# A three-stage layer in float32 parts: blocks of h moved by 64 bytes, ScalarE's copies first in a chunk, own PSUM banks for the plain chunks

### What does this kernel compute?

```python
def swiglu_ffn(h, w_in, w_out):              # h: 512 x 1024, d_ff = 2816
    gu = h @ w_in
    g, u = jnp.split(gu, 2, axis=-1)
    return (jax.nn.silu(g) * u) @ w_out

def reference(x, ...):
    x = x + 0.5 * swiglu_ffn(rms_norm(x, ffn1_norm), ffn1_w_in, ffn1_w_out)
    h = rms_norm(x, mix_norm)
    ...                                      # attention and recurrence on h
    x = x + concat([y_attn, y_rnn]) @ w_out_proj
    x = x + 0.5 * swiglu_ffn(rms_norm(x, ffn2_norm), ffn2_w_in, ffn2_w_out)
    return x
```

### What does the change do?

- `t_hi`, `t_lo` (the blocks of h), `x` and `raw` move to addresses 64 bytes off the multiples of 512 bytes on which the blocks of the weights lie; `act_hi`, `act_lo` and `h_hi`, `h_lo` stay on such multiples. To make room, `rows` shares a place with other tiles; its load moves to the second group of output chunks of the first network, and small work on it goes to that group's steps.
- `wino_step`: ScalarE copies Q6 before it negates the next chunk's weights (`minus_highs`, the base of an accumulating transfer), and Q1 before it makes `act_hi`; VectorE takes Q6 and Q5 before other work.
- The four plain chunks of a network each have two banks of their own (`PLAIN_BANKS`) where two chunks shared them, so a plain chunk's matmuls no longer wait for a product; the last of them waits for the root, which reads bank 6.
- `plain_step` is written out for each chunk: the blocks of h for pairs 0 and 1 are summed before chunk 0's step (in the first network ahead of the reciprocal of the root, in the second behind it), those of 2 and 3 in chunk 1, and splits lie in chunks 0 to 2; the weights of chunk 3 are split in step 0. In the second network the sum of squares is multiplied within chunk 0. `sq_sum` is cleared later.

```diff
@@ -167,43 +166,43 @@
...
-        x = region("x", [P, KT * SEQ], F32, tile_at(0))
-        raw = region("raw", [P, 2 * SLOT], F32, tile_at(8))
-        w_hi = region("w_hi", [P, 2 * SLOT], F32R, tile_at(16))
-        ws_hi = region("ws_hi", [P, 2 * BLOCK], F32R, tile_at(24))
-        ws_lo = region("ws_lo", [P, 2 * BLOCK], F32R, tile_at(26))
-        w_lo = region("w_lo", [P, 2 * SLOT], F32R, tile_at(28))
-        t_hi = region("t_hi", [P, 2 * KT * SEQ], F32R, tile_at(36))
-        t_lo = region("t_lo", [P, 2 * KT * SEQ], F32R, tile_at(52))
-        h_hi = region("h_hi", [P, KT * SEQ], F32R, tile_at(36))
-        h_lo = region("h_lo", [P, KT * SEQ], F32R, tile_at(44))
-        base = tile_at(52)
-        act_at = 68
-        act_hi = region("act_hi", [P, GROUP[1] * SEQ], F32R, tile_at(act_at))
-        act_lo = [region(f"act_lo{g}", [P, GROUP[g] * SEQ], F32R, tile_at(act_at + (14, 12)[g])) for g in range(2)]
-        pairbuf = [region(f"pairbuf{b}", [P, 4 * SEQ], F32, tile_at(act_at + (10, 6)[b])) for b in range(2)]
+        w_hi = region("w_hi", [P, 2 * SLOT], F32R, tile_at(0))
+        ws_hi = region("ws_hi", [P, 2 * BLOCK], F32R, tile_at(8))
+        ws_lo = region("ws_lo", [P, 2 * BLOCK], F32R, tile_at(10))
+        w_lo = region("w_lo", [P, 2 * SLOT], F32R, tile_at(12))
+        ACT_AT, T_LO_AT, T_HI_AT, X_AT, RAW_AT, T_SHIFT = 20, 50, 66, 82, 90, 64
+        act_hi = region("act_hi", [P, GROUP[1] * SEQ], F32R, tile_at(ACT_AT))
+        act_lo = [region(f"act_lo{g}", [P, GROUP[g] * SEQ], F32R, tile_at(ACT_AT + (14, 12)[g])) for g in range(2)]
+        pairbuf = [region(f"pairbuf{b}", [P, 4 * SEQ], F32, tile_at(ACT_AT + (10, 6)[b])) for b in range(2)]
+        sums = region("sums", [P, 4 * BLOCK], F32, tile_at(ACT_AT + 24))
+        up_s = region("up_s", [P, 2 * SEQ], F32, tile_at(ACT_AT + 28))
+        t_lo = region("t_lo", [P, 2 * KT * SEQ], F32R, tile_at(T_LO_AT) + T_SHIFT)
+        t_hi = region("t_hi", [P, 2 * KT * SEQ], F32R, tile_at(T_HI_AT) + T_SHIFT)
+        h_hi = region("h_hi", [P, KT * SEQ], F32R, tile_at(T_HI_AT))
+        h_lo = region("h_lo", [P, KT * SEQ], F32R, tile_at(T_HI_AT + 8))
+        x = region("x", [P, KT * SEQ], F32, tile_at(X_AT) + T_SHIFT)
+        raw = region("raw", [P, 2 * SLOT], F32, tile_at(RAW_AT) + T_SHIFT)
-        at = base
+        at = tile_at(ACT_AT)
...
@@ -327,7 +327,7 @@
 
 
-        q_parts = [[region(f"q_part{m}{n}", [P, HALF], F32, tile_at((36, 52)[m]) + n * 4 * KB2) for n in range(4)] for m in range(2)]
+        q_parts = [[region(f"q_part{m}{n}", [P, HALF], F32, tile_at((T_HI_AT, T_LO_AT)[m]) + T_SHIFT + n * 4 * KB2) for n in range(4)] for m in range(2)]
 
...
@@ -352,6 +352,12 @@
 
             return bank[3 * (c % 2) + n][:, 0:HALF]
+
+
+        PLAIN_BANKS = ((0, 1), (3, 4), (2, 7), (5, 6))
+
+        def plain_bank(f, c, g):
+            return bank[PLAIN_BANKS[c - C_FFN[f]][g]][:, :]
 
...
@@ -372,9 +378,6 @@
         EARLY_SQUARES = 3
         UNITS = [(h, qb) for h in range(HEADS) for qb in range(TT)]
-
-        T_SUMS = ((0, 1), (2, 3), (), ())
-        T_SPLIT = ((), (0, 1), (2, 3), ())
 
...
@@ -567,38 +572,45 @@
 
             def plain_step(f, c):
-                following = kind(c + 1)
                 k = c - C_FFN[f]
-                if following == "P" and k >= 2:
-                    highs(c + 1, IN_COLS)
-                if following == "W":
-                    minus_highs(c + 1)
-                    s_highs(c + 1, 0, c - 1)
-                    a_highs(c + 1)
-                    s_highs(c + 1, 2)
-                    s_highs(c + 1, 3)
-                for p in T_SPLIT[k]:
-                    t_highs(f, p)
-                for p in T_SUMS[k]:
-                    t_bases(f, p)
-                silu(f, c)
-                if following == "W":
-                    s_highs(c + 1, 5, c)
-                act_highs(f, c)
+                first_wino = C_FFN[f] + PLAIN[f]
+                if k == 0:
+                    for p in (0, 1):
+                        t_highs(f, p)
+                    highs(c + 3, IN_COLS)
+                    silu(f, c)
+                    t_bases(f, 2)
+                    act_highs(f, c)
+                    t_bases(f, 3)
+                if k == 1:
+                    silu(f, c)
+                    t_highs(f, 2)
+                    act_highs(f, c)
+                    minus_highs(first_wino)
+                    t_highs(f, 3)
+                if k == 2:
+                    silu(f, c)
+                    s_highs(first_wino, 0, c)
+                    act_highs(f, c)
+                    s_highs(first_wino, 2)
+                    s_highs(first_wino, 3)
+                    a_highs(first_wino)
+                if k == 3:
+                    silu(f, c)
+                    s_highs(first_wino, 5, c)
 
             def wino_step(f, c):
                 following = kind(c + 1)
+                copies(c, 0)
                 if following == "W":
                     minus_highs(c + 1)
                 else:
                     highs(c + 1, OUT_COLS[c - C_FFN[f] >= IN_AT[1]])
-                if kind(c - 1) == "W":
+                copies(c, 1)
+                if kind(c - 1) != "O":
                     act_highs(f, c - 1)
-                copies(c, 0)
                 if following == "W":
                     s_highs(c + 1, 0)
-                copies(c, 1)
-                if following == "W":
                     a_highs(c + 1)
...
@@ -647,11 +659,19 @@
                 highs(c0 + 1, IN_COLS)
                 if f == 0:
-                    squares(EARLY_SQUARES, KT)
+                    squares(EARLY_SQUARES, KT - 2)
+                t_bases(f, 0)
+                if f == 0:
+                    squares(KT - 2, KT - 1)
+                t_bases(f, 1)
+                if f == 0:
+                    squares(KT - 1, KT)
                     act.wait_ge(consts_made, CONSTS_FIRST)
-                if kind(c0 + 2) == "P":
                     highs(c0 + 2, IN_COLS)
-                root((1, 3)[f])
+                    root(1)
+                else:
+                    root(3)
+                    highs(c0 + 2, IN_COLS)
                 for c in range(c0, c0 + FFN_CHUNKS):
...
@@ -847,10 +867,10 @@
                 dve.reciprocal(rstd[:, :], rstd[:, :]).then_inc(rstd_made, 1)
 
-                dve.memset(sq_sum[:, :], 0.0).then_inc(dve_step, 1)
-                links[0] += 1
                 dve.wait_ge(rstd_made, n)
-                dve.wait_ge(dve_step, links[0])
+
+            def clear_squares():
+                link(dve.memset(sq_sum[:, :], 0.0))
 
...
@@ -955,7 +975,7 @@
                     if c - C_FFN[f] >= 2:
                         dve.wait_ge(act_low, FT * f + c - C_FFN[f] - 1)
-                    up = bank[3 * (c % 2) + 1][:, :]
+                    up = plain_bank(f, c, 1)
                 dve.tensor_tensor(both(up_s, c), up, both(gate_s, c), ALU.mult).then_inc(prod_made, 1)
...
@@ -965,44 +985,59 @@
                                   ALU.subtract).then_inc(act_low, 1)
 
-            def plain_step(f, c):
+            def gate(f, c):
                 k = c - C_FFN[f]
-                following = kind(c + 1)
-                if following == "P" and k >= 2:
-                    lows(c + 1, IN_COLS)
-                for p in T_SPLIT[k]:
-                    t_lows(f, p)
-                for p in T_SUMS[k]:
-                    t_made_of(f, p)
-                if following == "W":
-                    s4(c + 1)
-                    for op in S_OPS[:3]:
-                        s_lows(c + 1, op)
-                    s123(c + 2)
                 dve.wait_ge(g_done, (0, PLAIN[0])[f] + k + 1)
                 if k >= 2:
                     dve.wait_ge(prod_made, FT * f + k - 1)
-                dve.tensor_tensor(both(gate_s, c), bank[3 * (c % 2)][:, :], rstd[:, :], ALU.mult).then_inc(g_scaled, 1)
-                product(f, c)
-                if following == "W":
-                    s_lows(c + 1, 5)
-                act_lows(f, c)
-                if kind(c + 2) == "W" and following == "P":
-                    s123(c + 2)
+                dve.tensor_tensor(both(gate_s, c), plain_bank(f, c, 0), rstd[:, :], ALU.mult).then_inc(g_scaled, 1)
+
+            def plain_step(f, c):
+                k = c - C_FFN[f]
+                first_wino = C_FFN[f] + PLAIN[f]
+                if k == 0:
+                    gate(f, c)
+                    t_lows(f, 0)
+                    product(f, c)
+                    t_lows(f, 1)
+                    act_lows(f, c)
+                    lows(c + 3, IN_COLS)
+                if k == 1:
+                    gate(f, c)
+                    t_made_of(f, 2)
+                    product(f, c)
+                    t_made_of(f, 3)
+                    act_lows(f, c)
+                    s123(first_wino)
+                if k == 2:
+                    gate(f, c)
+                    t_lows(f, 2)
+                    product(f, c)
+                    t_lows(f, 3)
```

(99 more changed lines are left out.)

### What does the profiler show before the change?

The page is one execution under the profiler, slowest core; times in us unless marked ns, Lnnn a source line. Parts: engine busy times, 40 slices in busy tenths (PEclk is TensorE's granted clock), DMA queues, the critical chain, the costliest instruction groups (busy, mean ns, idle before and its releaser), DMA issues.

```text
span 935.4 us, 14482 instructions
## 1 busy us (share of the span) xinstructions
PE 905.8 (97%) x5450; PEld 797.3 (85%) x5450; DVE 669.1 (72%) x1196; ACT 474.6 (51%) x803; POOL 34.1 (4%) x61
## 2 busy tenths in 40 slices
PE   8889999999999999999997999989999999999998
PEld 7679988899999888777885778779988899999886
DVE  6878865688887575765879777778854688887442
ACT  7466622465664333356647654466622465665220
POOL 0000000000000000000000000000000000010000
PEclk9999999999999999999999999999999999999999
DMA  7147522566664234222221021247532676664340
GB/s 268 57 133 184 155 99 87 176 181 174 185 174 122 98 101 141 106 91 90 90 91 46 1 91 51 85 128 186 148 108 84 179 182 164 195 170 124 122 134 34
DMA packets 21500, 117.69 MB, mean 126 GB/s; under 512 B 2640, under 2 KB 2768, under 8 KB 14160
## 3 DMA queue, kind: packets, MB, share of 16 engines
q1 hardware_dynamic: 16128, 88.32, 27.1%
q0 software_dynamic: 5328, 28.84, 15.5%
HBM read 86.74 MB, written 2.10 MB: 95 GB/s over the span
## 4 chain that ended last, share of the span: by engine, by line
PE 53%; DVE 18%; ACT 16%; issue 11%; DMA 1%; SPq 0%; DVEq 0%; ACTq 0%
PE bank L1367 17%; PE bank L1369 16%; PE bank L1368 16%; ACT w_lo L521 4%; ACT w_hi L527 3%; DVE sums L892 3%; DVE ws_lo L904 2%; ACT ws_hi L538 2%; ACT act_hi L554 2%; ACT q_part L544 2%; DVE sq L943 1%; DVE up_s L929 1%; DVE sq L941 1%; DVE sq L935 1%; DVE w_lo L831 1%
## 5 line engine op out<-in xcount | busy, mean ns | idle before, releaser
L1367 PE MATMUL bank<-t_hi,w_hi 128*128 128x256 f32 (+1 forms) x848 | 256.7, 303 | 10.6 <-DVE up_s L959 5.4
L1368 PE MATMUL bank<-t_lo,w_hi 128*128 128x256 f32 (+1 forms) x848 | 254.7, 300 | 0.0
L1369 PE MATMUL bank<-t_hi,w_lo 128*128 128x256 f32 (+1 forms) x848 | 254.7, 300 | 0.0
L1367 PEld LDWEIGHTS bank<-t_hi,w_hi 128*128 128x128 f32 x848 | 163.0, 192 | 18.6 <-issue 7.8
L1368 PEld LDWEIGHTS bank<-t_lo,w_hi 128*128 128x128 f32 x848 | 163.2, 192 | 5.7 <-issue 0.5
L1369 PEld LDWEIGHTS bank<-t_hi,w_lo 128*128 128x128 f32 x848 | 163.0, 192 | 5.4
L501 ACT ACTIVATE w_hi<-raw 128x1024 fp32r<-128x1024 f32 (+2 forms) x106 | 89.0, 887 | 146.2 <-PE bank L1369 146.2
L1367 PE MATMUL bank<-act_hi,w_hi 128*128 128x512 f32 x352 | 137.0, 389 | 0.0
L1368 PE MATMUL bank<-act_lo,w_hi 128*128 128x512 f32 x352 | 137.0, 389 | 0.0
L1369 PE MATMUL bank<-act_hi,w_lo 128*128 128x512 f32 x352 | 136.9, 389 | 0.0
L831 DVE TENSOR_TENSOR w_lo<-raw,w_hi 128x1024 fp32r<-128x1024 f32 (+2 forms) x106 | 103.5, 1018 | 14.6 <-ACT w_hi L501 14.0
(11 more groups left out here) (216 smaller groups left out, 1532.4 us busy)
## 6 DMA issues: line engine op xcount, KB each, us to landing
raw<-w_in_dram SPq DMA_DIRECT2D x43, 1024.0 KB, 4.8
w_lo<-raw POOLq DMA_DIRECT2D x36, 768.0 KB, 5.7
raw<-w_out1b_dram SPq DMA_DIRECT2D x8, 768.0 KB, 4.3
raw<-w_qkv_dram SPq DMA_DIRECT2D x6, 1024.0 KB, 4.8
raw<-w_out2b_dram SPq DMA_DIRECT2D x8, 768.0 KB, 4.4
raw<-w_out1a_dram SPq DMA_DIRECT2D x8, 640.0 KB, 3.8
raw<-w_out2a_dram SPq DMA_DIRECT2D x8, 640.0 KB, 3.8
raw<-w_rnn_dram SPq DMA_DIRECT2D x4, 1024.0 KB, 4.8
```

The source lines that it names most:

```text
L1367: pe.matmul(dst, s_hi, m_hi, start=first, stop=False, skip_group_check=added)
L1368: pe.matmul(dst, s_hi, m_lo, start=False, stop=False, skip_group_check=added)
L1369: return pe.matmul(dst, s_lo, m_hi, start=False, stop=last, skip_group_check=added)
```

### How long did it take before?

| | before |
|---|---|
| median of 3 runs | 938.48 us (937.6 to 938.74) |
| profiled execution, own time | 937.22 us |
| its span | 935.4 us |
| granted TensorE clock, mean | 0.996 |
| TensorE busy | 905.8 us, 97% |
| VectorE busy | 669.1 us, 72% |
| ScalarE busy | 474.6 us, 51% |
| HBM | 95 GB/s over the span |

### What happened to the run time?

The kernel now needs 3.2% less time.

The kernel takes 907.61 us (median of four runs, 907.43 to 908.97) against 938.08 us for the kernel before (median of four runs beside it): a ratio of 0.9678, with a 95% interval from 0.9661 to 0.9695. Against the 910 us forecast, with a range from 876 to 924, that is 2.4 us less.

The account below looks back on a forecast made before the run. TensorE, busy for 97% of the span, was taken to bound the kernel where the change acts. Terms of 12 + 11 + 3 = 26 us gave 912; the forecast said 910, 8 times in 10 between 876 and 924.

Parts of the forecast that it names:

- The plain chunks: Plain chunks: TensorE's waits for `up_s` (5.4 us) and `w_lo` (4.5) and two slow restarts go; sum 12.7, taken as 12.
- two restarts at a low clock: Plain chunks: slow matmuls after two long TensorE waits, 1.4 us each, would go with the waits.
- The gap in the seven-product chunks: Seven-product chunks: copying Q6 first removes the fourth product's late start, 0.31 us a chunk, 11 us over 36 chunks.
- single larger waits: Seven-product chunks: larger waits of single chunks, 3.5 us in all, partly overlapping with the gap; 3 us added.
- The shift of h by 64 bytes: Matmuls on blocks of h moved off the grid: no term in the 26 us sum.
- the other case: Shift takes 0.01 us off 3,024 products: 30 us more, about 880; 4 chances in 10, in part or whole.
- The limit: If the shift shortens the products, VectorE would soon limit, so its gain may come only in part.
- The danger named: Seven-product chunks: negating w_lo waits behind Q6's copy, the transfer lands late; 0.8 us each, 29 in all, about 941.

### Why the prediction came out near, and which step of it failed

The main cause of the 30 us is that TensorE, busy nearly all the time, lost its waits: those of the plain chunks, and the late start of a product in the seven-product chunks. In the traces the plain chunks of both networks fell by 12.4 us and the seven-product chunks by 17.4. Three parts were taken back one at a time: with ScalarE's copies late again the kernel takes 919.3 us instead of 907.6, so their place is worth 11.7 us; with the plain chunks' banks shared again it takes 920.6 us, so the banks are worth 12.9 us; with the blocks of h back on the grid of the weights it takes 911.7 us, so the 64 bytes are worth 4.1 us. These prices need not add up to the whole, as banks and order work only together.

- **The plain chunks: 12 us forecast, 12.4 measured (13.2 without the shift, which costs 0.8 there).** The sum was the two kinds of wait of TensorE, for `up_s`, the product that frees a chunk's banks (5.4 us), and for `w_lo`, the low parts of the weights (4.5 us), and two restarts at a low clock. All but 1.0 us of the waits and both restarts went. The forecast named banks for the first wait and VectorE's order for the second, and this holds in a stronger form: neither helps without the other. With the banks alone the kernel took 937.9 us, as before, because the wait for `w_lo` grew from 4.5 to 11.1 us. With the new order and shared banks the plain stages took 53.2 us each, no less than before (53.15 and 50.30), because SiLU then stands behind a split that waits for chunk 1.
- **The gap in the seven-product chunks: 11 us, and 3 for single larger waits, forecast; 13.5 measured.** The cause holds: ScalarE ran two longer operations ahead of the copy of Q6, and the fourth product started late. With only these copies put late again, the stages of such chunks grew by 11.2 us. The size came out by parts that offset each other: in the trace before, the fourth product is late in 30 of the 36 chunks and not in all, in 26 of them by 0.2 to 0.35 us and in four by 0.6 to 2.0 us, 12.6 us together, and two waits for the transfer into `w_lo` make 1.3 more. In the trace the stages fell by 17.4 us; 3.9 of that is the shift (362.94 us without it, 359.06 with it), which leaves 13.5. The Trainium skill ("TensorE: Matmul & The Clock Gate", Architectural detail) says that ScalarE and VectorE take their queue strictly in order; the trace agrees: with the copies late, the product behind Q6 was done by 213.32 us, and its copy starts at 215.84, when `act_hi`, begun at 215.33, is finishing.
- **The shift of h by 64 bytes: the step that failed.** The sum left it at nothing, and the other case had it take all of the 0.01 us that a product shows beside its columns: 30 us, with 4 chances in 10, in part or whole. What it did is a fifth of that, and of two signs: a 256-column product on shifted blocks came every 117.8 ns instead of 120.0, and a 512-column one every 228.9 ns instead of 226.7. Over 3,024 and 384 products that is 6.7 us won and 0.8 lost. Late starts of TensorE, a wait of 1.26 us for the transfer into `w_lo` above all, took 2.8 us back, so the networks' stages gained 3.1 us. Of the 4.1 us, 0.95 lie in the mixer, where the granted clock was lower in that run, and where kernels without the shift differ among themselves as much. The step took the whole rest beside the columns as one cost that the address could remove, from rows that had no block off the grid; the difference of a 512- and a 256-column step shows how large the rest is, not what it is made of.
- **The limit and the danger.** VectorE was named as what would soon limit if every 256-column product became 0.01 us shorter. They became 0.002 us shorter, so that was not put to the test. The danger named was that the transfer into `w_lo`, begun later, makes TensorE wait 0.8 us in each chunk; it waited 1.6 us for it in two places. Without the shift, in the same order of the steps, there was no such wait, so the order alone does not bring it; why it comes with the shift was not shown.

The forecast was 910 and the time 907.6 us. Without the shift the kernel takes 911.7, where the sum of the waits had given 912, so for the waits the sum was near: the plain chunks gave more than their term (13.2 against 12) and the gap a little less (13.5 against 14). The last 2 us, from 912 to 910, had no term of their own; that the shift, left at nothing in the sum, then gave 3 to 4 us in the same direction is luck.

### What carries over to other kernels?

When the busiest engine waits in turn for two things, removing one alone may only lengthen the wait for the other, as it did here: look in the trace at when the second one would have been ready, and price both together. On an engine that runs in order, put the short operation that the bottleneck waits for ahead of the long ones that have time, and check what the long ones feed. When one chunk of a trace shows a gap, count in how many chunks it occurs before multiplying. A small cost that every step carries can be sized by comparing steps of two lengths, but whether a change of address removes it, and with which sign, only a run shows.

### What did the hardware show that was not expected?

Moving the streamed operand's blocks, with x and the raw weights, by 64 bytes made products of 256 columns 2.2 ns faster (117.8 against 120.0) and products of 512 columns 2.2 ns slower (228.9 against 226.7), on the mean and at a granted clock of 1.00 in both; moving them back undid both. The recorded length of the weight loads between these products fell as well, from 191 to 188 ns, while that of the loads for the second weights' products, whose operand was not moved, stayed at 188 (the loads by form, after and without the shift):

```profile
L1415 PEld LDWEIGHTS bank<-t_hi,w_lo 128*128 128x128 f32 x848 | 159.2, 188 | 5.2
...
L1413 PEld LDWEIGHTS bank<-act_hi,w_hi 128*128 128x128 f32 x352 | 66.1, 188 | 13.5
```

```profile
L1415 PEld LDWEIGHTS bank<-t_hi,w_lo 128*128 128x128 f32 x848 | 162.2, 191 | 5.1
...
L1413 PEld LDWEIGHTS bank<-act_hi,w_hi 128*128 128x128 f32 x352 | 66.1, 188 | 13.6
```

Why an address should do this is not shown by any run here; other shifts, or the same for the second weights' operand, were not tried.
